# Moving the gain multiply of the expert rows from VectorE to ScalarE, and each row gather ahead of a scatter

**Profile.** The page is one execution under the profiler, slowest core; times in us unless marked ns, Lnnn a source line. Parts: engine busy times, 40 slices in busy tenths (PEclk is TensorE's granted clock), DMA queues, the critical chain, the costliest instruction groups (busy, mean ns, idle before and its releaser), DMA issues. The chain is left out here.

```text
span 1090.3 us, 29394 instructions
## 1 busy us (share of the span) xinstructions
PE 1043.1 (96%) x12782; PEld 790.2 (72%) x12782; DVE 615.4 (56%) x1196; ACT 328.7 (30%) x536; POOL 206.6 (19%) x191
## 2 busy tenths in 40 slices
PE   8999999999999999999999999999999999989895
PEld 7999999966666549899875776577666666556664
DVE  5336664378975553344726657665755766565642
ACT  6323332166775552222421111111111110101100
POOL 1001300699200000100011222122122212112111
PEclk9999999999999999999999999999999999999998
DMA  7356784000116467767889999999999999999992
GB/s 248 115 162 203 229 276 140 1 14 2 40 42 212 135 232 259 218 230 272 317 304 393 394 393 394 374 397 392 402 374 385 403 391 385 388 399 398 399 372 54
DMA packets 89290, 292.70 MB, mean 268 GB/s; under 512 B 17025, under 2 KB 48449, under 8 KB 63541
## 3 DMA queue, kind: packets, MB, share of 16 engines
q1 hardware_dynamic: 78277, 272.78, 67.2%
q0 software_dynamic: 10752, 17.60, 6.1%
q10 hardware_dynamic: 128, 0.39, 0.1%
HBM read 272.46 MB, written 55.06 MB: 300 GB/s over the span
## 5 line engine op out<-in xcount | busy, mean ns | idle before, releaser
L2907 PE MATMUL bank<-w_all,xeT 128*32 128x256 f32 x6144 | 340.0, 379 | 20.6 <-DMA w_all<-in_w_up 13.8
L2907 PEld LDWEIGHTS bank<-w_all,xeT 128*32 128x32 f32 x6144 | 224.4, 110 | 133.0 <-issue 23.0
L2252 DVE STREAM_TRANSPOSE xeT<-xg 32x256 f32<-32x256 f32 x360 | 156.6, 435 | 136.5 <-DMA xg<-n_scr,tab 131.9
L2924 PE MATMUL bank<-w_all,hT 128*32 128x256 f32 x744 | 165.6, 379 | 0.0
L2928 PE MATMUL bank<-w_all,hT 128*32 128x512 f32 x744 | 129.3, 592 | 0.0
L1921 DVE TENSOR_TENSOR_SCAN keep<-keep,unseen 128x1024 f32<-128x1024 f32 (+7 forms) x64 | 94.8, 1515 | 37.8 <-ACT keep L1459 37.7
L1714 ACT ACTIVATE sgl<-bank 128x384 f32<-128x384 f32 x32 | 15.7, 491 | 323.6 <-PE bank L2907 323.6
L2440 PE MATMUL bank<-w_hi,xh 128*128 128x256 f32 x376 | 108.1, 288 | 0.1
L2440 PE MATMUL bank<-w_hi,xl 128*128 128x256 f32 x376 | 105.5, 281 | 0.0
L2440 PE MATMUL bank<-w_lo,xh 128*128 128x256 f32 x376 | 105.5, 280 | 0.0
L1262 POOL DMA_INDIRECT xg<-n_scr,tab x32 | 32.0, 999 | 375.4 <-issue 258.6
(11 more groups left out here) (319 smaller groups left out, 1475.3 us busy)
## 6 DMA issues: line engine op xcount, KB each, us to landing
w_all<-in_w_down SPq DMA_DIRECT2D x64, 1024.0 KB, 29.3
w_all<-in_w_gate SPq DMA_DIRECT2D x64, 1024.0 KB, 30.2
w_all<-in_w_up SPq DMA_DIRECT2D x64, 1024.0 KB, 29.8
k_scr<-in_cache_k SPq DMA_DIRECT2D x32, 256.0 KB, 3.5
v_scr<-in_cache_v SPq DMA_DIRECT2D x32, 256.0 KB, 3.4
pgk<-k_scr SPq DMA_DIRECT2D x32, 256.0 KB, 4.0
w_raw<-in_w_in SPq DMA_DIRECT2D x7, 1024.0 KB, 7.0
pgv<-v_scr SPq DMA_DIRECT2D x4, 1024.0 KB, 6.9
```

What stands on the lines that cost most here:

```text
L2252: last = dve.transpose(xeT[i][rows_of(s), :, rows_of(g)], lane[:, :, s, :])
L2907: lasts = [pe.matmul(pair_ps(i)[rows_of(q), g, :, :], xeT[i][:, k, rows_of(g)], pair_of(b, i, k, q), start=(k == 0 and g != 1), stop=(k == ...
L2924: return pe.matmul(y_right_ps(g), hT[:, ft, rows_of(g)], w[ft // 2][:, ft % 2, DA:D], start=first and g != 1, stop=ends, skip_group_check= ...
```

**Starting point.**

- median of 3 runs: 1092.05 us (1090.03 to 1092.71)
- profiled execution: 1092.05 us, span 1090.3 us
- TensorE matmuls busy: 1043.1 us, 96%
- VectorE busy: 615.4 us, 56%
- ScalarE busy: 328.7 us, 30%
- GpSimd busy: 206.6 us, 19%
- bytes moved: 292.70 MB, mean 268 GB/s

**Computes.**

```python
def channel_mixer(x, norm_g, w_group, w_expert, w_gate, w_up, w_down):
    n = rms_norm(x, norm_g).reshape(B * T, D)          # D = 1024
    return x + hier_moe(n, ...)

# hier_moe: choose 2 of 32 experts per token, sort the rows by expert, then for each block of rows
    return (jax.nn.silu(xb @ w_gate[e]) * (xb @ w_up[e])) @ w_down[e]   # 1024 -> 512 -> 1024
# and add each row, times its gate, to its token
    out = jax.ops.segment_sum(ys * row_w[:, None], row_tok, num_segments=T + 1)[:T]
```

**Patch.** The multiply by the gain on VectorE, one instruction over 768 elements per partition, becomes eight activations of 96 elements on ScalarE, after the silu and the kept rows of its block. TensorE now waits for ScalarE's semaphore as well as VectorE's. On GpSimd the gather of block b + 4 is issued ahead of the scatter of block b, where it was behind that scatter's landing.

```diff
             for b in range(NE - 1):
+                if b + 4 < NE:
+                    gather(b + 4)
                 scatter(b)
                 if b < NE - 2:
                     moved(b)
-                if b + 4 < NE:
-                    gather(b + 4)
...
+            def gains(b, i):
+
+                act.wait_ge(s_xc, b + 1)
+                for k in range(KT):
+                    last = act.activation(xeT[i][:, k, :], xeT[i][:, k, :], ACT.Copy, scale=gain_p[:, k:k + 1])
+                last.then_inc(s_xe, 1)
...
                     keep_rows(b, b)
                 silu(0, 0)
+                gains(2, 0)
 
             def block_act(i, b):
                 silu(b + 1, 1 - i)
                 if b + 2 < NE - 1:
                     keep_rows(b + 2, i)
+                if b + 3 < NE:
+                    gains(b + 3, 1 - i)
...
                         last = dve.transpose(xeT[i][rows_of(s), :, rows_of(g)], lane[:, :, s, :])
-                chain.link(last)
-                gain = gain_p[:, :].rearrange("p (k x) -> p k x", x=1).to_broadcast([P, KT, CAP])
-                dve.tensor_tensor(xeT[i][:, :, :], xeT[i][:, :, :], gain, ALU.mult).then_inc(s_xc, 1)
+                last.then_inc(s_xc, 1)
...
-                    pe.wait_ge(s_xe, blocks_turned(b) - 1)
+                    pe.wait_ge(s_xe, b)
...
                 elif half == 0:
-                    if not (type(b) is int and 2 <= b < NE):
-                        pe.wait_ge(s_xe, blocks_turned(b))
+                    pe.wait_ge(s_xe, b + 1)
                     pe.wait_ge(s_xc, b + 1)
```

**Predicted.** The prediction took the stream of 201 MB of expert weights as the bound, so 0 us of TensorE's 9.5 us wait for turned rows would be won, give or take 3 us: 1092 us, range 1086 to 1099 us.

**After the run.** New time over old: 1.0114, so slower.

The changed kernel takes 1105.11 us (median of 4 runs, 1101.19 to 1105.84) against 1091.04 us for the kernel before beside it: ratio 1.0114, 95% interval 1.0087 to 1.0141. It is slower by about 1.1%, outside the forecast range. The profiled execution took 1102.77 us, with a span of 1101.0 us.

A forecast was written before the change was run, and what follows sets the result against it.

The forecast's parts named there:

- the ring: Through GpSimd and ScalarE: later scatter's landing, kept rows, gather, next scatter; 15.5 us a turn against a 16.3 us pace.
- the transfers stay full and no byte is saved: Near the end of the weight stream: transfers saturated at 1.02 busy and 393 GB/s, the change saving no byte.
- the sum is 0 us of those 9.5: At TensorE's weight loads: of 9.5 us waiting for turned rows over 11 blocks, 0 us gained, give or take 3.
- the landing stays at 9.9 us: Later scatter, issue to landing: 9.9 us of the 15.5 us turn; stretching it by 1.5 us was held unlikely.
- the slow case: Gather ahead of scatter on GpSimd: 17.0 us a turn, 30 blocks losing about 20 us, 1112 us; slower given 0.22.
- the stretch of 1.5 us: Scatter's landing, with gather and scatter in flight together: 1.5 us longer would make the turn 17.0 us; held unlikely.

**Why the prediction was wrong: a ring of waits became slower than the weights.**

**The main cause.** The kernel became 1.1% slower because the change closed a ring through three queues: a scatter lands, ScalarE may then write the kept rows into the freed buffer, the gather waits for those rows to be read, and the next scatter stands behind the gather on GpSimd. A turn takes 17.10 us in the changed kernel, while before gathers were 16.22 us apart. TensorE is held by it because the gains stand behind the kept rows on ScalarE: in a second profile of the changed kernel its blocks began 15.52 us apart at first, and 17.27 us apart once it had used up its lead. The proof is in two edits. With 1.23 us more of kept rows on ScalarE the changed kernel went from 1103.26 to 1129.66 us, and the kernel before only from 1090.98 to 1092.74. With the gather issued between the scatter and the wait for its landing, which opens the ring, the loss fell from 1.1% to 0.31%, and TensorE waited 19.6 us for weights again, where the changed kernel had not waited for them at all.

**Right: the transfers stay full and no byte is saved.** The forecast held that the weight stream bounds the stage, and the transfer engines are at 1.02 in 900 to 1000 us before and after. That they are full does not show that they set the end, though: SyncE had issued the last weight load by 1040.38 us in the changed kernel, 4.3 us earlier than before (by 1044.70), while the last block's gate and up products began at 1064.76, 8.5 us later than before (1056.24).

**Wrong: "the sum is 0 us of those 9.5".** The 9.5 us are TensorE's wait for turned rows, which the change could remove. From a full weight stream it was concluded that the stream goes on setting the end. But a bound holds only while everything else is faster than it, and here nothing was faster by much: TensorE waited for weights just 14.8 us in all (13.8 for up, 1.0 for gate weights). With only the multiply moved to ScalarE, TensorE waited 23.1 us for the gains, 0 for weights, and the kernel took 1096.35 us, 0.5% more. The forecast took ScalarE as free since it was nearly idle; the trace of that kernel shows the activations between the last transpose and TensorE, 2.23 us in place of 0.96, and an engine with idle time still adds its duration to a path.

**Wrong: the ring was found, and put aside.** The forecast named this very ring as the way to a slower kernel, priced it at 15.5 us a turn, 17.0 if the scatter's landing stretched by 1.5 us, and held that unlikely, since the scatter already waited 3.04 us for VectorE after its gather, which covers the 2.20 us of kept rows. The step that failed is that the landing stays at 9.9 us: with 1.5 us more of it, the 3.04 us no longer cover what the ring adds. From issue to landing (min, median, max), the later scatter took in a second profile of the changed kernel:

```profile
DMA to landing us min/median/max: 4.4/11.4/12.3
```

Its median was 9.9 us before. It was 11.5 us with only the gather moved, 9.6 with only the multiply moved, and 9.8 with the gather issued right behind the scatter, where the gather's own median went from 8.6 to 11.1 us. So in these runs the one that is issued right behind the other lands later, and the change brought the scatter right behind the gather: GpSimd idled 0.30 us between them in the turn that follows, and 3.04 us before. The turn is 11.41 us of landing, 0.09 to the kept rows, 2.18 for these, and 3.42 from their end to the next later scatter (857.05 to 860.47): 17.10 us. The Trainium skill's "DMA: Bandwidth & Descriptors", section "SWDGE vs HWDGE vs iDMA", has a single queue for the transfers that GpSimd issues, and lets each transfer engine take turns between its queues; the trace agrees on the single queue, since the page of the profile lists one queue of software transfers, with 10,752 packets. No run here shows the taking of turns, nor that it is what makes the second transfer late.

**The size of the slow case was too large**, 20 us where the medians differ by 12 to 14. Its pace was right (17.0 against 17.10 us), partly by luck: the stretch of 1.5 us was a supposition with no row behind it, and the landing grew by just that, from 9.9 to 11.4 us. What it left out is that the gathers start 12.29 us earlier, because the first of them no longer waits for a scatter to land: 27 x (17.10 - 16.22) - 12.3 = 11.5 us, against a span longer by 10.7 us.

**What stays open.** Moving only the gather costs 0.48%, moving only the multiply 0.5%, both 1.1%. With the multiply on ScalarE, the ring is worth 0.6 to 0.8 points of the 1.1, as undoing it in two ways left 0.5% and 0.31%; those two results do not differ clear of noise. The profile with only the gather moved was of an execution of 1103.41 us, above its median of 1096.65, so what the ring costs without the multiply on ScalarE isn't read from it. The 0.31% that remain with the ring open are not explained either.

**What to carry to other kernels.**

Where a queue in order gets a transfer moved ahead of another, write down every wait that the moved one brings along and add up the whole turn, with landing times taken as longer than now; compare that turn with the pace of the stage, and not with the idle time seen at one wait. To test a suspected ring, put a known time into it and the same time into the kernel without the ring: here 1.23 us a turn cost 26.4 us in one and 1.8 us in the other. Where two transfers do not need each other's order, issue first the one that others wait for: here the scatter did not need the gather, and issuing it first gave most of the loss back.

**What the runs showed of the hardware.**

Eight activations of 96 elements take 2.23 us (357 to 376 ns each, overlapped), where VectorE's one multiply of 768 elements took 0.96 us.

Busy shares did not follow the time. The changed kernel was profiled twice, in executions of 1102.77 and 1103.88 us:

```profile
PE 1058.4 (96%) x12782; PEld 844.6 (77%) x12782; DVE 585.8 (53%) x1166; ACT 392.0 (36%) x776; POOL 205.4 (19%) x191
```

```profile
PE 1045.9 (95%) x12782; PEld 785.5 (71%) x12782; DVE 586.3 (53%) x1166; ACT 389.7 (35%) x776; POOL 204.0 (19%) x191
```

TensorE's matmuls are busy for 12.5 us more and its weight loads for 59.1 us more in the shorter of the two. The Trainium skill's "Trainium Kernel Development and Optimization", section "Performance Expectations", calls matmul busy time a bad metric for how close a kernel is to roofline, because matmuls are pipelined, and the busy share of weight loads a good one. In these two executions, with the same work in nearly the same time, the share of weight loads was the less steady of the two: 77% and 71%, against 96% and 95% for matmuls. What stretched TensorE's products in the first of them is not known.
